# Attention values of two key heads in one pair of column halves, softmax sums on VectorE and GpSimd, and a new order of the work

## The diff under test

The two key heads' steps alternate, and one job does the values of both: four matmuls of 64 weight columns and 256 streamed columns, the first head into PSUM partitions 0 to 63, the second into 64 to 127. The 65th column is gone. VectorE adds up the probabilities of the first head over the key blocks, GpSimd those of the second, and once a block TensorE sums them over the keys with eight matmuls of one column. The division, the output's transposes and its copy are done once a block instead of twice. The buffers of the y and x rows become single, exp has four buffers (and its first two steps write straight into the sums' buffers), the blocks are taken in another order, and the wishes, costs and urgencies of the planner are replaced (28 wishes in a table that is left out here).

```diff
...
+ORDER = [1, 0, 3, 8, 12, 13, 9, 7, 15, 10, 11, 14, 16, 4, 6, 5, 2]
...
-    BLOCKS = [1, 2, 0, 4, 6, 7, 8, 10, 9, 12, 11, 14, 15, 13, NB, 3, 5]
+    BLOCKS = [min(b, NB) for b in ORDER]
...
-        return in_arena(32960, NB * 2 * (HD + 1), F32).rearrange("p (b k d) -> p b k d", b=NB, k=2)
+        return in_arena(32960, NB * 2 * HD, F32).rearrange("p (b k d) -> p b k d", b=NB, k=2)
...
-            yt, xr = sb("yt", [P, 2, D]), sb("xr", [P, 2, D])
-            pt = sb("pt", [P, 3, 512])
-            oT = sb("oT", [P, 2, 512])
+            yt, xr = sb("yt", [P, D]), sb("xr", [P, D])
+            pt = sb("pt", [P, 4, 512])
+            psum = sb("psum", [P, 2, 2, 512])
+            oT = sb("oT", [P, 512])
...
-                return [(k0, kw, kv) for kv in range(2) for k0, kw in key_blocks(keys_of(j)[1])]
+                return [(k0, kw, kv) for k0, kw in key_blocks(keys_of(j)[1]) for kv in range(2)]
...
+            def probabilities(j, i):
+
+                kw, kv, T = steps(j)[i][1], steps(j)[i][2], queries(j)
+                if i < 2:
+                    return psum[0:kw, j % 2, kv, 0:4 * T]
+                return pt[0:kw, 2 * (later_of[j, i // 2] % 2) + kv, 0:4 * T]
...
-                            wish = spread(j - 3.112, j - 2.975, k, n)
-                            job("PE", "idx", j, k, 0.88 * wd + 8, wish, ("load_idx", j, 0), *key(2, c0 + wd))
+                            wish = spread(j + WISH["idx0"], j + WISH["idx1"], k, n)
+                            job("PE", "idx", j, k, 0.76 * wd + 90, wish, ("load_idx", j, 0), *key(2, c0 + wd))
...
-                        job("PE", "values", j, i, 7.0 * T + 60, j + (i + 1) / n, ("exp", j, i), ("load_v", c, 0), *before_first)
...
+                        if r:
+                            job(ADDS[kv], f"add{kv}", j, r, (4.16, 8.6)[ADDS[kv] == "POOL"] * T + 165, wish + WISH["add"] / n, ("exp", j, i),
+                                *([("values", j, 0)] if r == 1 else [(f"add{kv}", j, r - 1)]))
+                        if kv:
+                            job("PE", "values", j, r, 8.0 * T + 20 if T == P else 600, j + WISH["values"] + (i + 1) / n, ("exp", j, i - 1), ("exp", j, i), ("load_v", c, 0),
+                                *([("out_copy", j - 1, 0)] if r == 0 and j else []))
...
+                    job("PE", "sums", j, 0, 8.0 * T + 860, j + WISH["sums"], *([(f"add{kv}", j, last) for kv in range(2)] if last else [("exp", j, 0), ("exp", j, 1)]))
...
-                urge = {"SP": 0, "PE": 0, "ACT": 142, "POOL": 203, "DVE": 420}
...
-                    if j >= 2:
-                        sp.wait_ge(s["yX_ok"], 2 * (j - 1))
-                    go(yt[0:T, j % 2, :], y_d[seq[j], 0:T, :], f"b_y{j % 2}")
+                    if j >= 1:
+                        sp.wait_ge(s["yX_ok"], 2 * j)
+                    go(yt[0:T, :], y_d[seq[j], 0:T, :], "b_y")
...
-                def values(j, i):
+                def values(j, r):
...
-                    mm(PV[0:HD + 1, 0:4 * T], va[c][0:kw, k0 // P, kv, :], pt[0:kw, (n - 1) % 3, 0:4 * T],
-                       start=(k0 == 0), stop=(k0 + kw == keys_of(j)[1])).then_inc(s["pv_ok"], 1)
...
+                    half = min(4 * T, 256)
+                    for n0 in range(0, 4 * T, half):
+                        for kv in range(2):
+                            last = mm(PV[kv * HD:(kv + 1) * HD, n0:n0 + half], va[c][0:kw, k0 // P, kv, :],
+                                      probabilities(j, 2 * r + kv)[:, n0:n0 + half], start=(r == 0 and n0 == 0),
+                                      stop=(k0 + kw == keys_of(j)[1] and n0 + half == 4 * T))
+                    last.then_inc(s["pv_ok"], 1)
+
+                def sums(j, _):
+
+                    T = queries(j)
+                    if j == 0:
+                        pe.wait_ge(s["b_prep"], 1)
+                    if n_pairs(j) == 1:
+                        pe.wait_ge(s["exp_ok"], before(j + 1, n_main))
+                    for kv in range(2 if n_pairs(j) > 1 else 0):
+                        pe.wait_ge(s[f"add_ok{kv}"], later_of[j, n_pairs(j) - 1] + 1)
+                    out = take_bank("sums", j, 0)
+                    for h in range(8):
+                        last = mm(out[0:T, h:h + 1], psum[:, j % 2, h // GRP, (h % GRP) * T:(h % GRP + 1) * T], sum_scale[:],
+                                  start=True, stop=True)
+                    last.then_inc(s["sum_ok"], 1)
...
-                    if n > 3:
-                        act.wait_ge(s["pv_ok"], n - 3)
-                    A(pt[0:kw, (n - 1) % 3, 0:4 * T], LG[(n - 1) % 3][0:kw, 0:4 * T], ACT.Exp,
-                      scale=HD ** -0.5).then_inc(s["exp_ok"], 1)
-
-                def out_copy(j, kv):
+                    if i < 2:
+                        if j >= 2:
+                            act.wait_ge(s["sum_ok"], j - 1)
+                    elif later_of[j, i // 2] >= 2:
+                        q = later_of[j, i // 2] - 2
+                        j2, r2 = later_pairs[q]
+                        act.wait_ge(s["pv_ok"], before(j2, n_pairs) + r2 + 1)
+                        act.wait_ge(s[f"add_ok{i % 2}"], q + 1)
+                    A(probabilities(j, i), LG[(n - 1) % 3][0:kw, 0:4 * T], ACT.Exp, scale=HD ** -0.5).then_inc(s["exp_ok"], 1)
+
+                def out_copy(j, _):
                     T = queries(j)
                     if j >= 1:
-                        act.wait_ge(s["oX_ok"], 2 * (j - 1) + kv + 1)
-                    act.wait_ge(s["pv_ok"], before(j, n_main) + (kv + 1) * n_main(j) // 2)
-                    A(oT[0:HD + 1, kv, 0:4 * T], PV[0:HD + 1, 0:4 * T], ACT.Copy).then_inc(s["oT_ok"], 1)
+                        act.wait_ge(s["oX_ok"], j)
+                    act.wait_ge(s["pv_ok"], before(j + 1, n_pairs))
+                    A(oT[:, 0:4 * T], PV[:, 0:4 * T], ACT.Copy).then_inc(s["oT_ok"], 1)
...
+                def add_odd(j, r):
+
+                    i = 2 * r + 1
+                    q, p = later_of[j, r], probabilities(j, i)
+                    total = psum[0:steps(j)[i][1], j % 2, 1, 0:4 * queries(j)]
+                    pool.wait_ge(s["exp_ok"], before(j, n_main) + i + 1)
+                    if r == 1:
+                        pool.wait_ge(s["pv_ok"], before(j, n_pairs) + 1)
+                    else:
+                        pool.wait_ge(s["add_ok1"], q)
+                    G.tensor_tensor(total, total, p, ALU.add).then_inc(s["add_ok1"], 1)
...
-                def normalise(j, kv):
-
-                    T = queries(j)
-                    x3 = X[0:T, :].rearrange("p (h d) -> p h d", h=4)
-                    dve.wait_ge(s["oX_ok"], 2 * j + kv + 1)
-                    step(V.reciprocal(rs[0:T, 4 * kv:4 * kv + 4], x3[:, :, HD]))
-                    if kv == 0:
-                        dve.wait_ge(s[f"b_y{j % 2}"], 16 * (j // 2 + 1))
-                    y = yt[0:T, j % 2, 256 * kv:256 * kv + 256].rearrange("p (h d) -> p h d", h=4)
-                    step(V.tensor_tensor(y, y, rs[0:T, 4 * kv:4 * kv + 4].unsqueeze(2).broadcast_to([T, 4, HD]), ALU.mult))
-                    V.tensor_tensor(y, y, x3[:, :, 0:HD], ALU.mult).then_inc(s["on_ok"], 1)
+                def add_even(j, r):
+
+                    i = 2 * r + 0
+                    q, p = later_of[j, r], probabilities(j, i)
+                    total = psum[0:steps(j)[i][1], j % 2, 0, 0:4 * queries(j)]
+                    dve.wait_ge(s["exp_ok"], before(j, n_main) + i + 1)
+                    if r == 1:
+                        dve.wait_ge(s["pv_ok"], before(j, n_pairs) + 1)
+                    else:
+                        dve.wait_ge(s["add_ok0"], q)
+                    V.tensor_tensor(total, total, p, ALU.add).then_inc(s["add_ok0"], 1)
+
+                def invert(j, _):
+
+                    T = queries(j)
+                    dve.wait_ge(s["sum_ok"], j + 1)
+                    if j >= 1:
+                        dve.wait_ge(s["on_ok"], 2 * j)
+                    V.reciprocal(rs[0:T, :], ax_bank("sums", j, 0)[0:T, 0:8]).then_inc(s["on_ok"], 1)
+
+                def normalise(j, _):
+
+                    T = queries(j)
+                    dve.wait_ge(s["on_ok"], 2 * j + 1)
+                    dve.wait_ge(s["b_y"], 16 * (j + 1))
+                    y = yt[0:T, 0:512]
+                    y3 = y.rearrange("p (h d) -> p h d", h=8)
+                    step(V.tensor_tensor(y3, y3, rs[0:T, :].unsqueeze(2).broadcast_to([T, 8, HD]), ALU.mult))
+                    dve.wait_ge(s["oX_ok"], j + 1)
+                    y4 = y.rearrange("p (k h d) -> p k h d", k=2, h=GRP)
+                    x4 = X[0:T, :].rearrange("p (h k d) -> p k h d", h=GRP, k=2)
+                    V.tensor_tensor(y4, y4, x4, ALU.mult).then_inc(s["on_ok"], 1)
...
```

(79 more changed lines are left out.)

84 lines of the change are left out of this document (37 added, 47 removed).

## The program it belongs to

```python
def dsa_block(q, qi, w, qpos, k_all, v_all, ki_all, topk):        # topk = 256
    sc = jnp.einsum('bthd,bsd->bths', qi, ki_all)                 # indexer, 8 heads
    sc = jnp.einsum('bths,bth->bts', jax.nn.relu(sc), w)
    admissible = (kpos[None, :] // CHUNK) <= (qpos[:, None] // CHUNK)
    vals, idx = lax.top_k(jnp.where(admissible[None], sc, -jnp.inf), topk)
    ...
    logits = jnp.einsum('bthgd,btshd->bthgs', qg, kg) * (HEAD_DIM ** -0.5)
    logits = jnp.where(valid[:, :, None, None, :], logits, -jnp.inf)
    p = jax.nn.softmax(logits, axis=-1)
    o = jnp.einsum('bthgs,btshd->bthgd', p, vg)
...
ya = sparse_attention(...) * jax.nn.silu(ag)
out = x + jnp.einsum('btm,md->btd', jnp.concatenate([ya, yb, yc], axis=-1), w_out)
```

## Baseline

| what | before |
|---|---|
| time, median of 3 runs | 3764.61 us (3764.02 to 3766.56) |
| span of the profiled execution | 3764.6 us |
| TensorE busy (matmul) | 3496.1 us, 93% |
| TensorE weight loads | 1667.6 us, 44% |
| VectorE busy | 2624.7 us, 70% |
| ScalarE busy | 2299.6 us, 61% |
| GpSimd busy | 976.8 us, 26% |

### Its profile

One profiled execution on the slowest core, in us unless ns is written; L12 is line 12 of the kernel. 1 busy time (PEld: TensorE's weight loads), 2 busy tenths in 40 slices (PEclk: granted clock), 3 DMA queues, 4 the chain that ended last, 5 costly groups with the idle time before them and its releaser, 6 DMA issues. The chain is left out here.

```text
span 3764.6 us, 56941 instructions
## 1 busy us (share of the span) xinstructions
PE 3496.1 (93%) x17512; PEld 1667.6 (44%) x17620; DVE 2624.7 (70%) x6163; ACT 2299.6 (61%) x4386; POOL 976.8 (26%) x1742
## 2 busy tenths in 40 slices
PE   5999999997799999999989999999968999989998
PEld 2555555553233333333445555555523333333344
DVE  7777777776777787766346766666667877868562
ACT  6343433344889999987323333333367999998962
POOL 0001111113754443334001100000146544433330
PEclk8999999998799999999999999999978999999999
DMA  5322222225211110000141111111143111000101
GB/s 198 89 84 84 78 80 82 73 62 142 87 59 41 33 34 28 27 20 28 68 190 32 36 39 37 40 38 40 47 129 95 44 37 36 31 25 25 34 19 37
DMA packets 174156, 226.62 MB, mean 60 GB/s; under 512 B 77542, under 2 KB 114150, under 8 KB 172139
## 3 DMA queue, kind: packets, MB, share of 16 engines
q1 hardware_dynamic: 171882, 220.01, 19.1%
q0 software_dynamic: 1408, 3.96, 0.3%
q10 hardware_dynamic: 640, 0.13, 0.0%
HBM read 146.63 MB, written 77.39 MB: 60 GB/s over the span
## 5 line engine op out<-in xcount | busy, mean ns | idle before, releaser
L504 PE MATMUL PJ<-arena,hTh 128*128 128x512 f16 (+2 forms) x2176 | 809.5, 372 | 17.0 <-DVE arena L1039 17.0
L505 PE MATMUL PJ<-arena,hTh 128*128 128x512 f16 (+2 forms) x2176 | 808.6, 372 | 0.0
L1648 ACT ACTIVATE arena<-arena 128x384 bf16<-128x384 f32 (+9 forms) x480 | 659.0, 1377 | 89.2 <-POOL arena L1708 78.1
L507 PE MATMUL PJ<-arena,hTl 128*128 128x512 f16 (+3 forms) x1904 | 703.0, 369 | 0.0
L1554 PE MATMUL PV<-pt,arena 128*65 128x512 f32 x1088 | 562.3, 603 | 47.8 <-ACT pt L1628 27.3
L1705 POOL TENSOR_SCALAR arena<-arena 128x1 f32<-128x1 f32 (+1 forms) x720 | 290.7, 404 | 939.4 <-ACT arena L1648 936.5
L1628 ACT ACTIVATE pt<-LG 128x512 f32<-128x512 f32 (+1 forms) x612 | 347.1, 589 | 137.3 <-PE LG L1539 93.7
L1708 POOL TENSOR_SCALAR arena<-arena 128x1 f32<-128x1 f32 (+1 forms) x720 | 397.5, 552 | 75.6
L1619 ACT ACTIVATE arena<-AX 128x512 f32<-128x512 f32 (+5 forms) x688 | 346.3, 588 | 46.7 <-PE AX L1510 38.4
L1648 ACT ACTIVATE arena<-sc,arena 128x896 bf16<-128x896 f32 (+4 forms) x240 | 331.5, 1381 | 40.8 <-POOL arena L1708 38.7
L1801 DVE SCALAR_TENSOR_TENSOR arena<-arena 128x512 f32<-128x512 f32 (+5 forms) x406 | 266.5, 693 | 80.4 <-ACT arena L1619 72.6
(11 more groups left out here) (279 smaller groups left out, 6067.7 us busy)
## 6 DMA issues: line engine op xcount, KB each, us to landing
yt<-y_d SPq DMA_DIRECT2D x32, 512.0 KB, 3.6
out<-xr SPq DMA_DIRECT2D x32, 512.0 KB, 2.6
w_stage<-in SPq DMA_DIRECT2D x28, 512.0 KB, 4.1
w_d<-w_stage SPq DMA_DIRECT2D x56, 256.0 KB, 2.3
arena<-w_d SPq DMA_DIRECT2D x14, 1024.0 KB, 11.2
arena<-in SPq DMA_DIRECT2D x36, 256.0 KB, 5.6
x<-in SPq DMA_DIRECT2D x16, 512.0 KB, 4.5
y_d<-ga SPq DMA_DIRECT2D x32, 256.0 KB, 2.0
```

The lines of the kernel that those rows point to most:

```text
L504: mm(out, hTh[:, par, c, 0:T], weights(g, c, wh), start=(c == 0), stop=False)
L505: mm(out, hTh[:, par, c, 0:T], weights(g, c, wl), start=False, stop=False)
L507: last = mm(out, hTl[:, par, c, 0:T], weights(g, c, wh), start=False, stop=(c == DC - 1))
L1648: A(signs[p][0:T, 0:W], sc[u % 3][0:T, 0:W], ACT.Sign, scale=-1.0, bias=small[u % 3]["mid"][0:T, :], accum_out=small[u % 3]["cnta"][0:T, : ...
```

## On the chip

Run time went up by 1.8%.

| | before | after |
|---|---|---|
| time, median | 3765.6 us (3764.0 to 3767.4) | 3833.3 us (3825.5 to 3835.8) |
| ratio, 95% interval | | 1.0177 (1.0162 to 1.0191) |
| span of the profiled execution | 3764.6 us | 3830.5 us |
| granted TensorE clock, mean | 0.966 | 0.942 |

A forecast was written before the change was run, and what follows sets the result against it. TensorE was taken as the bound of the attention halves, though not alone. Its 101 us saving per half, less idle growth from 82 to about 120, left 125 us in both: 3764.6 - 125, about 3640 us, range 3565 to 3760.

The forecast's parts named there:

- 139 us of the values' matmuls: Each attention half: paired column halves stream 512 columns once, about 1.04 us a pair instead of 2.08, 139 us less TensorE work.
- 38 us for the sums: Each attention half: eight one-column f32 matmuls a block with their weight loads, 2.2 us a block, about 38 us in 17 blocks.
- That the two column halves run side by side: Values' matmuls in the attention halves: both column halves of TensorE's array work at once, a pair of heads about 1.04 us.
- The one way to a slower time that was named: Attention halves: column halves don't overlap, a pair stays 2.08 us, sums add 38 us a half, about 3840 us; nearly one in five.
- That TensorE is left with 101 us less a half, 202 in both: Each attention half: TensorE's busy time goes from 907.6 us, less 139 plus 38, to some 807 us.
- That all waiting costs 38 us more a half, adds included: Each attention half: TensorE's idle time grows from 82 to about 120 us, with adds standing between two of GpSimd's bisections.
- The adds' size: Each attention half: 119 VectorE adds of about 0.69 us, 82 us; as many GpSimd adds of 1.0 us, 117 us.
- That ScalarE, near 780 us of the half, leaves room: Each attention half: ScalarE stays near 780 us, among three engines carrying 760 to 810 us; 60 to 65 us still gained.
- That the order would not cost: Attention halves: the forecast's sum holds no separate cost for the new order of blocks and jobs.

## Afterwards

### Why the prediction was wrong

The forecast was 3640 us, 125 us faster; the kernel became 68 us slower. The working was: TensorE loses 139 us of the values' matmuls in each attention half and gets 38 us for the sums, so 202 us less in both halves; of that, 76 us are lost again as idle time of TensorE, for the adds, for ScalarE and for everything else. These rows are of the whole span of the profiled executions, in us; busy time times granted clock is an estimate of TensorE's work at full speed:

| kernel | TensorE busy | granted clock | busy x clock | TensorE idle |
|---|---|---|---|---|
| before | 3496.1 | 0.966 | 3377 | 268.5 |
| before, half of the values' work | 3350.7 | 0.960 | 3217 | 383.8 |
| after | 3462.5 | 0.942 | 3262 | 368.0 |
| after, adds cut to one column | 3430.4 | 0.952 | 3266 | 300.8 |

The two last kernels have the same TensorE work, and the product agrees within 4 us though their busy times differ by 32. TensorE's busy time fell by 34 us where 202 were forecast, and its idle time rose by 100 us where 76 were forecast. Point by point:

- **That the two column halves run side by side: right.** Records of a pair of heads took 1.11 us in the first attention half, where those of one head took 1.04 us. The one way to a slower time that was named, that they don't overlap and the kernel takes about 3840 us, came close to the number by chance: it was not what happened.
- **That TensorE is left with 101 us less a half, 202 in both: the step that failed on TensorE's side.** Two things are in it. First, 139 us a half was too much. It took the 1.04 us of a head's records for the time of a step, but the next matmul starts before the record ends. Before, a step had a record of 1.02 us at full clock and the next matmul started after 0.86 us:

```profile
1200.71 1.02 PE L1554 MATMUL PV<-pt,arena 128*65 128x512 f32 x2
1201.57 0.38 PE L1509 MATMUL AX<-arena 128*128 128x512 f16 x1
```

  After, a pair of heads took 1.02 us from start to start, and the sums of a block 1.78 us:

```profile
1310.31 1.08 PE L1586 MATMUL PV<-pt,arena 128*64 128x256 f32 x8
1311.33 0.39 PE L1566 MATMUL LG<-arena 128*128 128x512 f16 x1
...
1312.02 1.92 PE L1602 MATMUL AX<-sum_scale,psum 128*128 128x1 f32 x16
1313.80 0.41 PE L1613 MATMUL X<-ident,oT 128*128 128x128 f32 x2
```

  These are also the medians over the 469 and 192 places of the two attention halves where the next matmul starts before the record ends. By these spacings a pair saves 0.70 us, 94 us a half, and the sums cost 30 us: an estimate of 128 us less in both halves, not 202. The product in the table says nearly the same: 3377 to 3262, at an unchanged clock about 119 us of busy time. Second, the clock did not stay. At the clock of before, the work after would have kept TensorE busy for 3377 us, not 3462.5: an estimate of 86 us went to a lower clock, a term that the forecast left out. With the adds cut to one column it is still about 50 us.
- **That all waiting costs 38 us more a half, adds included: the step that failed on the adds, and the cause of the slower time.** The forecast named the place, between two of GpSimd's bisections for which ScalarE's counting waits, and gave it no price of its own. With the adds of both engines cut to one column the new kernel took 3735 us instead of 3833, so they cost 98 us: 67 us of TensorE's idle time and 32 of its busy time, at the same work. Cut on GpSimd alone the kernel took 3762 us, on VectorE alone 3785 us. ScalarE's wait for the bisections rose from 117 us before to 148, and fell to 129, 119 and 103 with VectorE's, GpSimd's and both adds cut. VectorE's adds act there too: with them whole and GpSimd's cut, the bisection's two operations took 613 and 476 ns; with both cut, 563 and 440. VectorE also accumulates the indexer's scores, and it was busy 338 of the 400 us between 1060 and 1460 us, 314 before; that this holds the work back was not isolated.
- **The adds' size: too small.** Forecast were 0.69 us on VectorE and 1.0 us on GpSimd. In the same half they took 0.84 and 1.41 us. VectorE's took 690 ns once GpSimd's were away, so its size was right and the slowing by GpSimd was left out. GpSimd's still took 1.38 us with VectorE's cut, so its price, half of a bf16 operation on 1,024 elements, was too low by itself.
- **That ScalarE, near 780 us of the half, leaves room: not so in the middle of the half.** Between 1060 and 1460 us of the kernel before, ScalarE is busy 379 of 400 us and TensorE 371. With half of the values' work taken out of that kernel, TensorE's busy time fell by 145 us, its idle time rose by 115 us, and the time fell by 26 us, from 3762 to 3736. With ScalarE's counting halved the kernel before fell by 107 us, and the same cut of the values was then worth 65 us. So in the kernel before, ScalarE with its rounds of counting hides most of what TensorE saves. For the new body this is not shown: without its adds it is 30 us faster than the kernel before with full counting, and only 40 us faster with the counting halved in both.
- **That the order would not cost: not refuted.** The new body in the old order, with plain places for the new jobs, took 3932 us, 99 us more than in the new one. Nothing shows the new order to be a cause of the loss.

**The main cause of the outcome:** the adds cost 98 us, measured by cutting them to one column, and all the rest of the change brought only 30 us: 98 - 30 = 68 us slower. These are differences of measured times. Without the adds, TensorE's work is lighter by only 115 us at an unchanged clock (3377 to 3266) and not by 202, and of that about 50 us went to a lower clock and 32 us to idle time, which leaves the 30 us within 3 us. The 115 and 50 us are estimates.

What stays open is how the 98 us split between GpSimd's place in the bisection chain, the slowing of VectorE and of the bisections, and VectorE's plain load; the single cuts of 71 and 48 us overlap by 21. Why the clock fell in the new body is not isolated either. The sum of idle time doesn't explain it: the kernel before with half of the values' work had more of it (383.8 us) and a higher clock (0.960).

### What to carry to other kernels

A record's length is not the time it takes from the engine: count from the start of one matmul to the start of the next (0.86 us, not 1.02), or the saving comes out too large. Before an engine's saving is counted as time, look at its rival in the same short stretch, not in the mean of a whole phase: 379 of 400 us leaves little room, however much the phase's 790 of 990 seems to show. Work moved from the busiest engine to idle ones is not free when it stands in their order between links of a chain; ask which wait lengthens, and cut that work to one column to price it. Two cuts made singly and together (here values and counting: 26, 107 and 176 us) tell whether one engine hides the other. And compare busy time times granted clock beside busy time: 3496 to 3462 us looked like almost nothing saved, 3377 to 3262 shows the work that did go.

### What the runs showed of the hardware

- **Two f32 matmuls in column halves run at the same time.** Four matmuls of 64 weight columns and 256 streamed ones (eight records) took 1.08 us, and the one 65-column matmul of 512 before (two records) 1.02 us; from start to start 1.02 us for two heads against 0.86 us for one, so 1.7 times as fast for the pair. The timeline of the kernel after at 1408 us, start and length in us, PE and its weight loads:

```profile
1408.31 0.63 PEld L1586 LDWEIGHTS PV<-pt,arena 128*64 128x64 f32 x8 [0.43 <-ACT pt L1679]
1408.31 1.08 PE L1586 MATMUL PV<-pt,arena 128*64 128x256 f32 x8
```

  The Trainium skill, page "TensorE: Matmul & The Clock Gate", section "Part 3: Packing small matmuls — row/col tiling", has a measured speed-up of 2.38 times for three 32-column tiles at once. The trace agrees in kind, with 1.7 times for two tiles of 64 columns.

- **A VectorE add and a GpSimd add, both reading two f32 tiles from SBUF, nearly exclude each other.** The timeline of VectorE in the kernel after:

```profile
1407.53 0.70 DVE L1830 TENSOR_TENSOR psum<-psum,pt 128x512 f32<-128x512 f32 x1 [1.33 <-ACT pt L1679]
1408.50 1.69 DVE L1830 TENSOR_TENSOR psum<-psum,pt 128x512 f32<-128x512 f32 x1 [0.26 <-ACT pt L1679]
```

  and of GpSimd:

```profile
1408.37 1.27 POOL L1770 TENSOR_TENSOR psum<-psum,pt 128x512 f32<-128x512 f32 x1
```

  GpSimd's add starts first and takes its 1.27 us. VectorE's, started 0.13 us later, takes 1.69 us instead of 0.70 and ends at 1410.19 us, 0.55 us after GpSimd's. The Trainium skill, page "SBUF — State Buffer", section "Who interferes with whom", states that a VectorE instruction with two SBUF inputs contends with a GpSimd instruction that reads SBUF, and that the port pair they share is an exclusive lock; the trace agrees, with the 1.69 us. In the run with GpSimd's adds cut to one column the mean of VectorE's adds fell from 835 to 690 ns.

- **TensorE's clock fell across a gap, and its busy time alone does not tell it.** Between 1060 and 1460 us it was granted 0.98 of full speed in the kernel before at 371 us busy, 1.00 with half the counting at 390 us, 0.97 with half of the values' work at 343 us, and 0.93 in the kernel after at 346 us. TensorE of the kernel after was busy from 1390 to 1397.4 us at a clock of 1.00, then idle for 6.3 us, waiting for ScalarE:

```profile
1390.00:1397.40 7.40, 7.38 (x42) 3.38 (x39) 7.30 (x7) 2.07 (x3) 7.05 (x6) 1.00 0.00 0
...
1403.67 1.01 PE L1526 MATMUL AX<-arena 128*128 128x512 f16 x2 [6.29 <-ACT arena L1664]
```

  From 1404 to 1407 us its clock was granted at 0.50 (1.2 GHz) and the 512-column f16 matmuls have records of 0.63 us; from 1407.5 to 1411.5 us it was at 1.00 (2.4 GHz) and they have 0.38 us. The windows of these two stretches:

```profile
1404.00:1407.00 3.00, 3.00 (x8) 0.88 (x7) 2.20 (x6) 3.00 (x6) 1.16 (x3) 0.50 0.03 8
1407.50:1411.50 4.00, 3.90 (x20) 1.49 (x20) 3.71 (x6) 4.00 (x7) 3.01 (x5) 1.00 0.01 4
```

  Eight matmul records fit into the first 3 us, twenty into the next 4 us, eight of them the short ones of a values' job. Over the whole span the granted clock was 0.966 before and 0.942 after, which is worth an estimated 86 us of TensorE's busy time (3462.5 us against 3377 us for the same work at 0.966).
